# Two transformer blocks with expert layers: order of two weight panels, a first panel in halves, and one product moved within a layer norm

### What is the reference?

```python
x = first_block(...)            # attention, spatial gating, cross attention to mem, 16 experts
for i in range(2):              # stick-breaking attention, then retention
    shift, scale, gate = split(silu(c) @ ada_w[i, 0] + ada_b[i, 0], 3)
    h = x * (1 + scale) + shift
    y = mixer_i(h)
    x = layer_norm(ALPHA * x + (1 + gate) * y, ln_g[i, 0], ln_b[i, 0])
    shift, scale, gate = split(silu(c) @ ada_w[i, 1] + ada_b[i, 1], 3)
    y = grouped_moe(x * (1 + scale) + shift)       # 16 experts
    x = layer_norm(ALPHA * x + (1 + gate) * y, ln_g[i, 1], ln_b[i, 1])
```

### Which lines change?

Three things. The modulation panel 10 is loaded ahead of the dense panel `("sb", 0)` instead of behind it, and 18 ahead of `("ret", 0)`; ScalarE copies the panel's result before it rounds that dense panel, and rounds the last two quarters behind the turned rows. The first dense panel of the kernel, `("ckv", 0)`, is loaded in two halves, with a semaphore each. In the layer norm behind a mixer VectorE multiplies the first half of row tile 1 by the gate between the variance of row tile 0 and the wait for its power.

```diff
-                 ("sb", 0): (10, 11), ("sb", 5): (12, 13), ("sb_out", 1): (14, 15, 16, 17),
-                 ("ret", 0): (18, 19), ("ret", 10): (20,), ("ret", 11): (21,), ("ret_out", 3): (22, 23)}
+                 ("moe", 0): (10,), ("sb", 0): (11,), ("sb", 5): (12, 13), ("sb_out", 1): (14, 15, 16, 17),
+                 ("moe", 1): (18,), ("ret", 0): (19,), ("ret", 10): (20,), ("ret", 11): (21,), ("ret_out", 3): (22, 23)}
...
+    first_in = [S("half_even"), landed[place[("ckv", 0), 0][0]]]
+    HALVES_BEFORE = (16, 0)
...
-                        pe.wait_ge(S(("half_even", "half_odd")[a]), 32 * (L + 1))
+                        pe.wait_ge(S(("half_even", "half_odd")[a]), HALVES_BEFORE[a] + 32 * (L + 1))
...
-                load(place[key, 0][0], *src)
+                if key == ("ckv", 0):
+                    to = slot(place[key, 0][0]).rearrange("p (c n) -> p c n", n=512)
+                    for h in range(2):
+                        c = slice(KC // 2 * h, KC // 2 * h + KC // 2)
+                        sp.dma_start(to[:, c], src[0][:, c]).then_inc(first_in[h], 16)
+                else:
+                    load(place[key, 0][0], *src)
...
-            act.wait_ge(landed[r], landed_at)
+            if n:
+                act.wait_ge(landed[r], landed_at)
             size = stream[order.index(key)][1][1] // QUARTERS
             for q in parts:
                 if n and q < QUARTERS - 1:
                     act.wait_ge(S("quarter_read"), (QUARTERS - 1) * (n - 1) + q + 1)
                 elif n:
                     act.wait_ge(*freed_by[split_keys[n - 1]])
+                else:
+                    act.wait_ge(first_in[q // 2], 16)
...
         if ("sb", 0) in order:
-            split_next(("sb", 0))
             ada_copy(10)
+            split_next(("sb", 0), parts=(0, 1))
             turn_split("sbx", KC)
+            split_next(("sb", 0), parts=(2, 3))
             ada_copy(11)
...
         if ("ret", 0) in order:
-            split_next(("ret", 0))
             ada_copy(18)
+            split_next(("ret", 0), parts=(0, 1))
             turn_split("rx", KC)
+            split_next(("ret", 0), parts=(2, 3))
             ada_copy(19)
...
+            def gated(t, h):
+
+                o = result(dve, (*key, t, h))
+                link(V.tensor_tensor(o, o, GB[:, 512 * h:512 * h + 512], ALU.mult))
+                return o
+
             for t in range(NT):
                 for h in range(2):
-                    o = result(dve, (*key, t, h))
-                    link(V.tensor_tensor(o, o, GB[:, 512 * h:512 * h + 512], ALU.mult))
+                    o = result(dve, (*key, 1, 0)) if (t, h) == (1, 0) else gated(t, h)
                     v = X[:, t, 512 * h:512 * h + 512]
                     drain(V.tensor_tensor(v, o, v, ALU.add), (*key, t, h))
                     read(dve, (*key, t, h))
-                rstd(row_moments(t, EPS_LN, False))
+                k = row_moments(t, EPS_LN, False)
+                if t == 0:
+                    gated(1, 0)
+                rstd(k)
                 layer_row(t).then_inc(S("xn_ready"), 1)
```

### Where does the old version spend its time?

How to read it: one execution, slowest core, us unless ns; L and a number is a source line. 1 busy time by engine, 2 the same in 40 slices (tenths; PEclk the granted TensorE clock), 3 DMA queues, 4 the chain that set the end, 5 groups by cost and what they waited for, 6 DMA issues and landing times.

```text
span 1444.1 us, 20713 instructions
## 1 busy us (share of the span) xinstructions
PE 1306.9 (91%) x7694; PEld 809.8 (56%) x7695; DVE 571.7 (40%) x1234; ACT 432.8 (30%) x693; POOL 407.8 (28%) x190
## 2 busy tenths in 40 slices
PE   6999998889899899998889999699998979998985
PEld 6887787543334388776333344299886853343422
DVE  5598555522112243447223222376007062422224
ACT  4554443211111236443111111145445331111110
POOL 5893544100000067151000000169964710000000
PEclk9999999999999999999999999999999999999998
DMA  9565567899999995429499999986635479999962
GB/s 356 198 223 178 190 234 291 364 407 416 426 428 425 397 357 189 175 66 404 186 392 413 426 428 424 391 324 212 224 117 219 160 321 398 415 426 428 425 247 108
DMA packets 96829, 448.05 MB, mean 310 GB/s; under 512 B 8092, under 2 KB 10056, under 8 KB 77384
## 3 DMA queue, kind: packets, MB, share of 16 engines
q1 hardware_dynamic: 93056, 445.87, 77.9%
q10 hardware_dynamic: 3656, 0.57, 0.2%
HBM read 445.38 MB, written 1.05 MB: 309 GB/s over the span
## 4 chain that ended last, share of the span: by engine, by line
PE 62%; DMA 20%; DVE 9%; issue 3%; ACT 3%; POOL 2%; SPq 1%; DVEq 0%; ACTq 0%; POOLq 0%
PE ps L432 61%; DMA ring_hi<-in_moe_w_up 9%; DMA ring_lo<-in_w_up 8%; DMA ring_lo<-in_ada_w 3%; POOL WLO L2604 1%; SPq L1260 1%; DVE Z L2020 1%; DVE Z L2008 1%; DVE Z L2021 1%; DVE Z L2019 1%; DMA ring_lo<-in_w_ckv 1%; PE ps L454 1%; POOL RS L2573 1%; ACT WHI L1403 0%; PE ps L897 0%
## 5 line engine op out<-in xcount | busy, mean ns | idle before, releaser
L2604 POOL TENSOR_TENSOR WLO<-ring_lo,WHI 128x1024 fp32r<-128x1024 f32 (+1 forms) x154 | 376.9, 2464 | 675.2 <-ACT WHI L1403 673.4
L432 PE MATMUL ps<-ring_lo,Z 128*64 128x512 f32 x1328 | 435.4, 603 | 24.0 <-DMA ring_hi<-in_moe_w_up 5.3
L432 PE MATMUL ps<-ring_hi,Z 128*64 128x512 f32 x1072 | 379.7, 605 | 20.2 <-DMA ring_lo<-in_w_up 7.1
L432 PEld LDWEIGHTS ps<-ring_lo,Z 128*64 128x64 f32 x1328 | 137.8, 138 | 226.3 <-issue 208.2
L1403 ACT ACTIVATE WHI<-ring_lo 128x1024 fp32r<-128x1024 f32 (+1 forms) x160 | 166.3, 1049 | 204.5 <-PE ps L432 191.4
L432 PEld LDWEIGHTS ps<-ring_hi,Z 128*64 128x64 f32 x1072 | 116.0, 139 | 154.1 <-issue 139.3
L2271 DVE TENSOR_TENSOR Z<-ps,Z 64x512 f32<-64x512 f32 x48 | 33.1, 689 | 331.9 <-ACT Z L1610 325.4
L1610 ACT ACTIVATE Z<-ps 64x512 f32<-64x512 f32 x48 | 28.4, 591 | 344.2 <-PE ps L432 344.2
L432 PE MATMUL ps<-WHI,HTH 128*128 128x512 f32 x320 | 126.4, 395 | 5.0 <-DVE HTL L2473 1.6
L432 PE MATMUL ps<-WLO,HTH 128*128 128x512 f32 x320 | 125.1, 391 | 0.0
L432 PE MATMUL ps<-WHI,HTL 128*128 128x512 f32 x320 | 125.1, 391 | 0.0
(11 more groups left out here) (297 smaller groups left out, 1704.2 us busy)
## 6 DMA issues: line engine op xcount, KB each, us to landing
ring_lo<-in_ada_w SPq DMA_DIRECT2D x24, 2048.0 KB, 8.9
ring_lo<-in_moe_w_gate SPq DMA_DIRECT2D x22, 2048.0 KB, 15.8
ring_hi<-in_moe_w_up SPq DMA_DIRECT2D x20, 2048.0 KB, 17.5
ring_lo<-in_moe_w_down SPq DMA_DIRECT2D x15, 2048.0 KB, 16.1
ring_lo<-in_w_up SPq DMA_DIRECT2D x14, 2048.0 KB, 18.4
ring_hi<-in_moe_w_down SPq DMA_DIRECT2D x13, 2048.0 KB, 15.5
ring_lo<-in_ret_w_in SPq DMA_DIRECT2D x12, 2048.0 KB, 10.5
ring_hi<-in_w_gate SPq DMA_DIRECT2D x9, 2048.0 KB, 16.5
```

What stands on the lines that cost most here:

```text
L432: return nc.tensor.matmul(o, l, r, start=start, stop=stop, skip_group_check=True)
L2604: nc.gpsimd.tensor_tensor(WLO[:, q, 0:size], slot(r)[:, q * size:(q + 1) * size], WHI[:, q, 0:size].bitcast(F32), ALU.subtract).then_inc(S ...
```

### How fast was the old version?

| | |
|---|---|
| median of 3 runs | 1450.96 us (1449.73 to 1451.45) |
| the profiled execution, own time | 1445.98 us |
| its span | 1444.1 us |
| mean granted clock of TensorE | 0.975 |
| busy share PE / DVE / ACT / POOL | 91% / 40% / 30% / 28% |
| chain that ended last | PE 62%, DMA 20%, DVE 9%, issue 3%, ACT 3%, POOL 2% |
| TensorE idle until a modulation panel landed | 11.4 us in 2 waits, the longer 6.2 us |
| normalised rows behind the first expert stage, on VectorE | 506.44 to 509.17 us |
| turns of these rows, on TensorE | 511.40 to 513.80 us |
| first dense product behind them | from 516.03 us |

### Did it help?

Slower: a run takes 0.60% more time than it did.

The kernel after takes 1458.12 us (median of 5 runs, 1454.48 to 1463.22), the kernel before 1450.22 us (5 runs, 1446.50 to 1451.45). The ratio is 1.0060, with a 95% interval of 1.0034 to 1.0087: slower by about 8 us. The profiled execution took 1458.12 us, with a span of 1456.2 us (before 1445.98 and 1444.1), so the two traces differ by 12.1 us, more than the medians do.

What follows compares the result with a forecast made beforehand. The prediction took TensorE, almost without a gap, to be bound by when its next input arrives. Start -2.3, first expert stage +2.5, second +0.7 and layer norm 0 sum to +0.9 us: about 1452 us, range 1447.5 to 1456.

Steps and rivals of the forecast that it cites:

- Behind the first expert stage: Ahead of the first dense product: panels swap landing times, GpSimd's first quarter delays the power and the rows; +2.5 us.
- Behind the second expert stage: Same order there, but a longer product (256 columns) ahead of the turns goes, which about pays for it; +0.7 us.
- The start: Kernel start: half of the first dense panel arrives some 2.6 us earlier, row turns limit the gain; -2.3 us.
- the spell of lower clock: TensorE's first products: the early start also spares them a lower clock, 1.5 us more; part of the strongest opposing case.
- The layer norm: Early gate product: VectorE's 0.65 us idle is filled, but TensorE fills the needed bank only when it ends; 0 us.

Runs made afterwards that it cites:

- both edits together: Changed kernel with the rewritten read, powers ahead of the first subtraction and all four quarters rounded ahead of the turned rows: 1451.19 us, 1.0009 of the kernel before.

### Why was the prediction wrong?

**The cause.** The forecast was 1452 us, with a range up to 1456; the kernel took 1458.12 us. The swapped panels make the dense panel land where the modulation panel landed before (ScalarE could start on it 5.3 and 5.5 us later than before, counted from the last scatter), while GpSimd's program still subtracts that panel's first low quarter before it raises the variances to the power. The normalised rows wait for a weight panel that they do not need. In the traces the stretches from the last scatter of the first and of the second expert stage to the next layer norm's power grew by 4.2 and 6.7 us, of the 12.1 us between the traces. The experiments all hold one rewritten read, with which the changed kernel took 1460.23 us and the kernel before, without it, 1447.62 us beside it. With the powers moved ahead of that quarter, and nothing else, the time fell to 1448.70 us; with the order of the panels put back it fell to 1446.64 us. The early power brought no gain over the kernel before: in its trace TensorE waited 1.4 and 4.0 us for the next modulation panel instead.

**Behind the first expert stage: mechanism right, size too small by what came later.** The prediction let the panels swap their landing times, saw the power held back, and charged 2.5 us. From the last scatter to the first dense product it was 13.8 us before and 16.5 us after: +2.6 us. But 1.6 us more were lost behind that product (137.4 us from there to the next layer norm's power before, 139.0 after): the third and fourth quarters are rounded only behind the turned rows, and GpSimd began on them at 519.74. With all four quarters rounded ahead of the rows it was 137.4 us again, against 138.0 us with the late quarters and the same rewriting.

**Behind the second expert stage: the step that failed.** The prediction had +0.7 us, since "there the swap removes a longer product (256 columns) ahead of the turns, which about pays for it". It measured +6.7 us. Up to the first dense product it was +2.1 us (17.7 to 19.9 us from the last scatter): the rows came later than the spared product could pay for, and the turns, behind 6.6 us of idle, ran at a granted clock of 0.50 (1.2 of 2.4 GHz) in 3.68 us, against 1.00 and 1.97 us. The modulation product behind them took 4.81 instead of 3.65 us. Together that is 2.9 us, more than the 2.1 us that the swap saved on the product ahead of the turns (3.65 instead of 5.78 us). The other 4.6 us came behind the first dense product, where the prediction did not look: it has no term for the rounding of the last two quarters behind the turned rows, which stands in the diff. These late quarters put five subtractions of GpSimd beside three of VectorE's four wide operations on the carried rows and beside a low quarter that VectorE makes itself: 3.3 us each instead of 1.2. TensorE waited 3.31 us for that quarter, and its granted clock was 0.66 over the 5 us that hold the end of the wait (964 to 969), where the kernel before had 1.00 over the 100 us from its first dense product (946 to 1046).

**The two costs are one chain.** With the late power, the rounding order matters: four quarters rounded ahead of the turns brought the changed kernel from 1460.23 to 1452.93 us, and the 4.6 us were gone. With the power early it makes no difference that shows: 1448.70 us with the late quarters (1.0017 of the kernel before, 1.0002 to 1.0032) and 1451.19 us without (1.0009, 0.9983 to 1.0036). The early power starts VectorE's row of operations 6 us sooner after the last scatter, and the slow ones end in time. A wait that is hidden by slack costs nothing until something else uses up the slack.

**The start: right in kind, too large.** 2.3 us were credited for the panel in halves. ScalarE began 2.5 us earlier and the spell of lower clock went (granted clock 0.84 before and 1.00 after, from 12 to 20 us), but TensorE's first product came only 1.5 us earlier, since the low part of the turned rows became what it waited for (1.41 us), and it stood 1.40 us for the second low quarter. At the norm ahead of the first expert stage the kernel was ahead by 1.3 us. In whole runs this does not show: 0.9990 of the kernel before with the halves, 0.9988 without.

**The layer norm: right.** The moved product waits 0.70 us for TensorE's bank, where VectorE had waited 0.65 us for the power. From the start of the first gate product to the start of the last normalisation it is 11.30 us before and 11.36 us after.

**Left open.** The last expert stage, which the change does not touch, took 275.5 to 275.9 us in the three profiled kernels with the old order and 278.7 to 282.6 us in the five with the new one. Its granted clock was 0.98 in the former and 0.95 to 0.96 in the latter, which goes with the time: TensorE was busy 248.5 us of it instead of 243.7 us with the same 1275 products, and its idle time did not grow. Why the clock differs was not found, it was not tested, and each kernel has one trace. It is 3.6 of the 12.1 us between the traces of before and after. With four quarters ahead it is 7 us, most of what that kernel's span (1452.6 us) has over the kernel before with the same rewriting (1444.3 us), so how much of its loss is the late power's is open. It may also be why both edits together (1451.19 us, 282.4 us in this stage) do not beat the powers alone (278.7 us).

### What carries over to other kernels?

Before a load is moved behind another, list every engine that touches the moved data and what stands behind it in that engine's program: here a weight quarter stood ahead of a power on GpSimd, in a function that the diff did not touch. Then follow the delayed work forward and see whose operations it will run beside. And a wait that the profile names is not yet a gain: TensorE's waits for the modulation panel (11.4 us) covered the norm, and without them it waited 15 us for the norm itself; with the norm early, it waited 5.4 us for the modulation panel after that.

### What did the runs show of the hardware?

VectorE's operations with two SBUF inputs over 128 x 1024 took 1.22 us alone and 3.3 us beside GpSimd's subtractions, and these went from 2.35 us each to 3.3 us (16.39 us for five). Both slowed to the same period, a little under the sum of the two alone (1.22 + 2.35 = 3.57 us). VectorE's operations with one input in PSUM and one in SBUF kept their 0.69 us, beside the same subtractions:

```profile
962.16 10.54 POOL L2604 TENSOR_TENSOR WLO<-ring_lo,WHI 128x1024 fp32r<-128x1024 f32 x4 [0.99 <-ACT WHI L1403]
...
962.37 0.68 DVE L2510 TENSOR_TENSOR Z<-ps,CS 128x512 f32<-128x512 f32 x1
963.08 2.17 DVE L2512 TENSOR_TENSOR Z<-Z,CS 128x512 f32<-128x512 f32 x1
```

(kernel before: the product from PSUM takes 0.68 us, the same size from SBUF 2.17 us.) The Trainium skill, page "SBUF — State Buffer", section "SBUF: two separate sides", says that VectorE and GpSimd hold one pair of ports under an exclusive lock, and that an operation of VectorE with two SBUF inputs takes it only against a GpSimd operation that reads SBUF. The traces agree, on both kinds of VectorE's operands; every subtraction of GpSimd here reads SBUF, so the condition on GpSimd's side is not tested.
